# Results of the last two expert blocks of a mixture layer brought to their tokens by weighted products on TensorE

**Profile.** The page is one execution under the profiler, slowest core; times in us unless marked ns, Lnnn a source line. Parts: engine busy times, 40 slices in busy tenths (PEclk is TensorE's granted clock), DMA queues, the critical chain, the costliest instruction groups (busy, mean ns, idle before and its releaser), DMA issues.

```text
span 1964.3 us, 28061 instructions
## 1 busy us (share of the span) xinstructions
PE 1880.5 (96%) x11704; PEld 1321.5 (67%) x11723; DVE 719.6 (37%) x1227; ACT 633.3 (32%) x1034; POOL 66.9 (3%) x136
## 2 busy tenths in 40 slices
PE   5999999979999999999999999999999999899998
PEld 2888785323334888785333335767699989689998
DVE  4593513000003593513000003304255567646554
ACT  2325401111113325401111112032144446645443
POOL 0000001101001000001101001000000000000000
PEclk9999999999999999999999999999999999999999
DMA  9669854999975665853999957779955533434440
GB/s 388 275 258 381 343 215 163 427 428 427 427 310 224 272 258 217 331 226 149 425 429 427 423 202 294 304 313 420 404 205 190 193 128 109 160 139 156 188 171 21
DMA packets 52736, 541.12 MB, mean 275 GB/s; under 512 B 6816, under 2 KB 11168, under 8 KB 21664
## 3 DMA queue, kind: packets, MB, share of 16 engines
q1 hardware_dynamic: 42656, 505.66, 63.7%
q0 software_dynamic: 9984, 34.09, 4.6%
HBM read 589.53 MB, written 29.62 MB: 315 GB/s over the span
## 4 chain that ended last, share of the span: by engine, by line
PE 79%; DMA 8%; DVE 7%; ACT 2%; issue 2%; DVEq 1%; SPq 0%; POOL 0%; POOLq 0%; ACTq 0%
PE bank L1285 14%; PE bank L983 10%; PE bank L946 9%; PE bank L947 9%; PE bank L948 9%; PE bank L1309 7%; DMA ring<-in_w_up 5%; PE bank L993 3%; PE bank L1471 3%; PE bank L1111 2%; PE bank L1398 1%; DMA ring<-in_ada 1%; PE bank L1419 1%; DMA ring<-in_lru_w_out 1%; DVE h_t L2248 1%
## 5 line engine op out<-in xcount | busy, mean ns | idle before, releaser
L946 PE MATMUL bank<-split_x,split_w 128*128 128x256 f32 x1024 | 290.0, 283 | 2.3 <-DVE split_w L2565 2.3
L947 PE MATMUL bank<-split_x,split_w 128*128 128x256 f32 x1024 | 289.8, 283 | 0.0
L948 PE MATMUL bank<-split_x,split_w 128*128 128x256 f32 x1024 | 289.8, 283 | 0.0
L2447 DVE TENSOR_TENSOR hidden<-cqkv,bank 128x256 f32<-128x256 f32 x46 | 19.4, 422 | 520.5 <-ACT cqkv L1789 520.5
L946 PEld LDWEIGHTS bank<-split_x,split_w 128*128 128x128 f32 x1024 | 196.6, 192 | 3.3 <-DVE split_w L2565 3.3
L947 PEld LDWEIGHTS bank<-split_x,split_w 128*128 128x128 f32 x1024 | 196.6, 192 | 0.0
L948 PEld LDWEIGHTS bank<-split_x,split_w 128*128 128x128 f32 x1024 | 196.6, 192 | 0.0
L2565 DVE TENSOR_TENSOR split_w<-ring,split_w 128x1024 fp32r<-128x1024 f32 x128 | 156.3, 1225 | 92.6 <-ACT split_w L1902 92.6
L1902 ACT ACTIVATE split_w<-ring 128x1024 fp32r<-128x1024 f32 x128 | 133.7, 1049 | 92.1 <-PE bank L948 91.4
L946 PE MATMUL bank<-hx_hi,ring_lo 128*128 128x256 f32 (+1 forms) x528 | 151.9, 288 | 0.8 <-DVE ring_lo L2275 0.8
L947 PE MATMUL bank<-hx_lo,ring_lo 128*128 128x256 f32 (+1 forms) x528 | 149.2, 283 | 0.0
(11 more groups left out here) (381 smaller groups left out, 2622.5 us busy)
## 6 DMA issues: line engine op xcount, KB each, us to landing
ring<-in_ada SPq DMA_DIRECT2D x48, 2048.0 KB, 11.5
ring<-in_w_down SPq DMA_DIRECT2D x32, 2048.0 KB, 17.0
ring<-in_w_gate SPq DMA_DIRECT2D x32, 2048.0 KB, 13.5
ring<-in_w_up SPq DMA_DIRECT2D x32, 2048.0 KB, 18.7
ring<-in_mlp_w SPq DMA_DIRECT2D x32, 2048.0 KB, 7.8
ring<-in_w_in SPq DMA_DIRECT2D x16, 2048.0 KB, 11.5
mix<-in_w_gate SPq DMA_DIRECT2D x14, 2048.0 KB, 15.7
mix<-in_w_up SPq DMA_DIRECT2D x14, 2048.0 KB, 20.4
```

What stands on the lines that cost most here:

```text
L946: pe.matmul(out, hi, x_hi, start=start, stop=False, **kw)
L947: pe.matmul(out, hi, x_lo, start=False, stop=False, **kw)
L948: return pe.matmul(out, lo, x_hi, start=False, stop=stop, **kw)
```

**Old kernel.**

| | us |
|---|---|
| median of 3 runs | 1965.71 |
| lowest and highest | 1965.56, 6713.94 |
| profiled execution, its own time | 1965.89 |
| profiled execution, span | 1964.3 |
| TensorE busy in the span | 1880.5 (96%) |
| VectorE, ScalarE, GpSimd busy | 719.6, 633.3, 66.9 |
| DMA, mean | 275 GB/s |

**Reference program.**

```python
def grouped_moe(h, w_router, router_bias, w_gate, w_up, w_down):
    ...
    _, eidx = lax.top_k(masked, TOP_K)                      # TOP_K = 2
    sel = jnp.take_along_axis(scores, eidx, axis=-1)
    w = sel / sel.sum(-1, keepdims=True)
    combine = (jax.nn.one_hot(eidx, N_EXPERTS, dtype=jnp.float32) * w[..., None]).sum(-2)
    y = jnp.zeros(t.shape, jnp.float32)
    for e in range(N_EXPERTS):
        he = jax.nn.silu(t @ w_gate[e]) * (t @ w_up[e])
        y = y + combine[:, e:e + 1] * (he @ w_down[e]).astype(jnp.float32)
    return y.astype(h.dtype).reshape(B, S, D)

# in each layer:  x = x + g2 * grouped_moe(h, ...), then the next layer's norm of x
```

**Change tried.** Blocks 21 and 22 are no longer stored and gathered. A matrix `share` (tokens by 128 result rows) with the routing weight where a token's chosen row is one of theirs, and zero elsewhere, is built on VectorE ahead of the block loop and transposed on TensorE and copied by ScalarE behind block 2. The results of the two blocks share two tiles of 128 rows, and eight products with `shareT` add them to the transposed sums of the other rows. Those other rows are gathered after the store of block 20; the products that transpose them stand ahead of (half 0) and behind (half 1) the down products of block 22. ScalarE weights the gathered halves before it copies block 22's result. The 47 and 4 filler products are gone.

```diff
-STORES = [len(range(i, NB, 2)) for i in range(2)]
+STORES = [len(range(i, NB - 2, 2)) for i in range(2)]
+WEIGHTED = 2
...
+        share = view(mix, 14720, TT, 2 * P)
+        shareT = view(mix, 14720 + TT * 2 * P, 2, T)
+        y_banks = [5, 6, 7, 1]
...
# TensorE, down products
+                            at = CAP * (1 - g if n == NB - 1 else g)
...
+                    if n == WEIGHTED:
+                        pe.wait_ge(MV.sem, MV.at("shares", l))
+                        for i in range(2):
+                            for t in range(TT):
+                                ins = pe.transpose(banks[7][:, T * i + P * t:T * i + P * t + P],
+                                                   share[:, t, P * i:P * i + P], ident)
+                        ins.then_inc(MP.sem, MP.one("shares"))
...
+                def earlier_results(t):
+
                     pe.wait_ge(MV.sem, MV.at(f"y{t}", l))
                     for k in range(KT):
-                        ins = pe.transpose(banks[k // 2][...], ys[:, t, P * k:P * k + P], ident)
+                        pe.matmul(y_of(k)[:, P * t:P * t + P], ys[:, t, P * k:P * k + P], ident,
+                                  start=(t == 0 and k % 2 == 0), stop=True, skip_group_check=True)
+
+                hidden_rows(NB - 1)
+                earlier_results(0)
+                down(NB - 1)
+                earlier_results(1)
+                pe.wait_ge(MA.sem, MA.at(f"out{NB - 1}", l))
+                for k in range(KT):
+                    ins = pe.matmul(y_of(k), outs[k // 4][:, P * (k % 4):P * (k % 4) + P], shareT[:, k // 4, :],
+                                    start=False, stop=True, skip_group_check=True)
+                    if k % 2:
+                        ins.then_inc(MP.sem, MP.one(f"yT{k // 2}"))
...
# GpSimd
-                while done < NB:
+                while done < NB - 2:
                     store(done)
                     done += 1
...
# ScalarE
+                def last_out(n):
+
+                    act.wait_ge(MP.sem, MP.at(f"d{n}", l))
+                    for i in range(2):
+                        act.wait_ge(out_stored[i], (l + 1) * (32 * STORES[i]))
+                    for i in range(2):
+                        rows_ = slice(CAP * (i + n - (NB - 2) & 1), CAP * (i + n - (NB - 2) & 1) + CAP)
+                        ins = act.activation(outs[i][rows_, :], banks[2 + n % 2][rows_, :], ACT.Copy)
+                    ins.then_inc(MA.sem, MA.one(f"out{n}"))
...
-                    if n:
+                    if n == NB - 1:
+                        last_out(n - 1)
+                    elif n:
                         expert_out(n - 1)
...
                 hidden_rows(NB - 1)
-                expert_out(NB - 1)
-                act.preload_act_table_set(LN_EXP)
                 for t in range(TT):
                     act.wait_ge(ys_full[t], l * 32 + 32)
                     act.activation(ys[:, t, :], ys[:, t, :], ACT.Copy, scale=wts[:, t:t + 1])\
                         .then_inc(MA.sem, MA.one(f"y{t}"))
+                last_out(NB - 1)
+                act.preload_act_table_set(LN_EXP)
...
# VectorE, behind "one hot"
+                for i in range(4):
+                    ts(numbers[:, CAP * i:CAP * i + CAP], count[:, 0:CAP], float(last_rows[(i + 1) // 2 % 2]), None, ALU.add)
...
+                for t in range(TT):
+                    ts(share[:, t, :], numbers, at[:, t:t + 1], wts[:, t:t + 1], ALU.is_equal, ALU.mult)
+                    ts(second[:, t, :], numbers, at[:, TT + t:TT + t + 1], wts[:, TT + t:TT + t + 1], ALU.is_equal, ALU.mult)
+                dve.drain()
+                tt(share, share, second, ALU.add).then_inc(MV.sem, MV.one("shares"))
```

More of the change, by code:

```diff
@@ L400, in moe_steps @@
         act += [f"hT{n - 1}"] * (n > 0) + [f"sg{n}"] + pair + [f"out{n - 1}"] * (n > 0)
+        if n == WEIGHTED:
+            pe.append("shares")
+            act.append("shares")
     pe += [f"hT{NB - 1}", f"d{NB - 1}"]
-    act += [f"hT{NB - 1}", f"out{NB - 1}"]
-    return pe + four("yT"), act + ["y0", "y1"], [f"h{n}" for n in range(NB)] + ["y0", "y1"]
+    act += [f"hT{NB - 1}", "y0", "y1", f"out{NB - 1}"]
+    return pe + four("yT"), act, ["shares"] + [f"h{n}" for n in range(NB)] + ["y0", "y1"]
 MOE_PE, MOE_ACT, MOE_DVE = moe_steps()
@@ L1308, in down @@
                         for g in range(2):
-                            ins = pe.matmul(banks[2 + n % 2][CAP * g:CAP * g + CAP, :],
+                            at = CAP * (1 - g if n == NB - 1 else g)
+                            ins = pe.matmul(banks[2 + n % 2][at:at + CAP, :],
                                             hTs[n % 2][:, k % 2, CAP * (k // 2):CAP * (k // 2) + CAP],
@@ L1329, in _ @@
+                y_of = lambda k: banks[y_banks[k // 2]][:, T * (k % 2):T * (k % 2) + T]
+                def earlier_results(t):
                     pe.wait_ge(MV.sem, MV.at(f"y{t}", l))
                     for k in range(KT):
[L1331 to L1334, removed]
+                        pe.matmul(y_of(k)[:, P * t:P * t + P], ys[:, t, P * k:P * k + P], ident,
+                                  start=(t == 0 and k % 2 == 0), stop=True, skip_group_check=True)
@@ L1336, in _ @@
                 for k in range(KT):
                     if k % 2 == 0:
-                        keep_busy(pe, banks[6], 2)
+                        keep_busy(pe, banks[4], 2)
                         pe.wait_ge(AC.sem, AC.at(SQ0[k // 2], l))
-                    ins = pe.matmul(banks[7][:, 0:T], ones, h_t[:, k, :], start=(k == 0), stop=(k == KT - 1))
+                    ins = pe.matmul(banks[0][:, 0:T], ones, h_t[:, k, :], start=(k == 0), stop=(k == KT - 1))
                 ins.then_inc(PE.sem, PE.one("next norm"))
@@ L1404, in _ @@
                 lru_input("gelu", 3, i)
-            outs = [r_job(f"out{i}") for i in range(4)]
-            for b in outs:
+            r_outs = [r_job(f"out{i}") for i in range(4)]
+            for b in r_outs:
                 pe.matmul(b[:, :], zeros[:, 0:P], zeros[:, :], start=True, stop=True, skip_group_check=True)
@@ L1418, in _ @@
                     for k in range(n):
-                        ins = pe.matmul(outs[o // 2][:, T * (o % 2):T * (o % 2) + T], wo[:, k, P * o:P * o + P],
+                        ins = pe.matmul(r_outs[o // 2][:, T * (o % 2):T * (o % 2) + T], wo[:, k, P * o:P * o + P],
                                         gelu[:, 4 * u + k, :], start=False, stop=False, skip_group_check=True)
@@ L1570, in _ @@
                            heads(as_f32(zeros[:, :]), pieces)).then_inc(cleared, 16)
-            pieces = CAP * XB * D // (P * T)
-            pool.dma_start(y_rows[CAP * NE:, :].rearrange("r d -> (r d)").rearrange("(p a n) -> p a n", p=P, n=T),
+            pieces = CAP * (XB + 1) * D // (P * T)
+            pool.dma_start(y_rows[CAP * (NE - 1):, :].rearrange("r d -> (r d)").rearrange("(p a n) -> p a n", p=P, n=T),
                            heads(as_f32(zeros[:, :]), pieces)).then_inc(cleared, 16)
@@ L1810, in _ @@
                         token_rows(PAIR_BEHIND[n])
-                    if n:
+                    if n == NB - 1:
+                        last_out(n - 1)
+                    elif n:
                         expert_out(n - 1)
+                    if n == WEIGHTED:
+                        act.wait_ge(MP.sem, MP.at("shares", l))
+                        act.activation(shareT, banks[7][:, :].rearrange("p (i t) -> p i t", i=2), ACT.Copy)\
+                            .then_inc(MA.sem, MA.one("shares"))
                 hidden_rows(NB - 1)
-                expert_out(NB - 1)
-                act.preload_act_table_set(LN_EXP)
                 for t in range(TT):
@@ L1823, in _ @@
                 act.wait_ge(PE.sem, PE.at("next norm", l))
-                rstd(act, banks[7], rs[:, 0, :], D).then_inc(AC.sem, AC.one("next norm"))
+                rstd(act, banks[0], rs[:, 0, :], D).then_inc(AC.sem, AC.one("next norm"))
             def norm_act(A, V, Pj, bank, sq, name, ready):
@@ L2442, in _ @@
                 ins.then_inc(DV.sem, DV.one("one hot"))
+                numbers = krs[:, 0:2 * P]
+                last_rows = [CAP * (NE - 1), CAP * (NE + XB - 1)]
+                for i in range(4):
+                    ts(numbers[:, CAP * i:CAP * i + CAP], count[:, 0:CAP], float(last_rows[(i + 1) // 2 % 2]), None, ALU.add)
+                dve.drain()
+                second = view(mix, 14720 + TT * 2 * P, TT, 2 * P)
+                for t in range(TT):
+                    ts(share[:, t, :], numbers, at[:, t:t + 1], wts[:, t:t + 1], ALU.is_equal, ALU.mult)
+                    ts(second[:, t, :], numbers, at[:, TT + t:TT + t + 1], wts[:, TT + t:TT + t + 1], ALU.is_equal, ALU.mult)
+                dve.drain()
+                tt(share, share, second, ALU.add).then_inc(MV.sem, MV.one("shares"))
                 def hidden(n):
@@ L2457, in _ @@
                         dve.wait_ge(MP.sem, MP.at(f"yT{k // 2}", l))
```

(2 more changed lines are left out.)

**Estimate beforehand.** A serial tail at each mixture layer's end, not TensorE's products, was taken to set the time. The first add 8.1 us earlier, less about 1.1 for the norm's sums, leaves 7.0 in each of two layers: 14 us, 1952 us, range 1946 to 1960.

**After the run.** Run time stayed within half a per cent, down by 0.31%.

| | before | after |
|---|---|---|
| median, us (11 runs of each, together) | 1965.58 | 1959.23 |
| lowest to highest, us | 1963.45 to 1967.53, and one run of 6713.94 | 1956.46 to 1961.41 |
| ratio of after to before, 95% interval | | 0.9969 [0.9959, 0.9978] |
| profiled execution, its own time, us | 1965.89 | 1961.15 |
| profiled execution, span, us | 1964.3 | 1959.6 |

The kernel became 6.4 us faster (0.3%, and the interval leaves out 1); 14 had been forecast, and 1959.2 lies in the stated range (1946 to 1960) near its upper end.

The account below looks back on a forecast made before the run.

Parts of the forecast that it names:

- the serial tail: At each mixture layer's end: last down products end at 605.7 us, first add to `x_t` starts 14.6 us later.
- the store of block 20 would land 3 us after its issue: Before the gather: store issued at 591.1 us, gather starts near 594.1, its halves land near 600.5 and 603.8.
- ScalarE's order: After block 21: two half-partition copies (0.60 us each), hidden rows (0.4), weighting half 0 (1.15), ending at 603.9 us.
- eight transposing products (1.1): On TensorE after about 4 us idle: half 0's gathered rows take 1.1 us, ahead of block 22's down products (3.7).
- products of half 1: On TensorE after block 22's down products: hidden by the last copy, 1.2 us.
- hold the norm's sums back by 1.1 us: After the first add: the remaining six new products (2.6 us) delay the norm's sums by about 1.1 us.
- building and transposing `share`: Beside the first blocks, where weight transfers are waited for: nothing counted.
- The first add to `x_t`: At the first mixture layer's end: starts near 612.2 us instead of 620.3, 8.1 us earlier.
- The two mis-sized terms: At the layer's end: half 0's transposing products at 1.1 us, and half 1's hidden by the last copy of 1.2.

**Why the direction was right and only half of the gain came.**

The main cause of the gain: the gather of the tokens' rows, which used to follow the last expert block, now runs beside that block. In the best order tried, holding the gather back behind the last block's products cost 23.0 us (1950.4 to 1973.3 us). The two tails grew by 25 us in it, of which 4.8 were transposing products at a lowered clock; the other 20 are more than the change gained in any form tried (at most 16.2, from 1966.6 to 1950.4).

The main cause of the missing half: the transposing products of the gathered rows' first half (half 0, the first 128 tokens), forecast at 1.1 us, took 3.6. They were written in a form that needs two instructions for a block, and they ran at a lowered clock behind a wait in which TensorE had no work. With filler products in that wait and the one-instruction transpose form the kernel took 1952.5 us, where 1952 had been forecast.

The forecast knew the order that put this length on the path: half 0's products stand ahead of the last block's down products on TensorE. These started 7.6 us behind block 21's; with the two exchanged they started 1.7 us behind them, and the kernel took 1950.4 us instead of 1959.2, in the two-instruction form and without filler in the wait.

Point by point, for the first mixture layer:

- That the serial tail, not TensorE's work, sets the time there: right. Tails shorter by 7.5 us in sum made the kernel faster by 6.4.
- That the store of block 20 would land 3 us after its issue, and the gather start near 594.1 us of the span and land by 603.8: right; the gather started at 594.7, 3.3 us after the store was issued, and had landed by 604.2.
- That ScalarE's order (two half copies, hidden rows, weighting) and VectorE's add would have half 0 ready at 605.2, with TensorE idle for about 4 us: right. It was ready at 605.35, and TensorE had been idle for 3.7 us. The copies of 64 partitions took 0.59 us each, like one of 128.
- **The step that failed:** that TensorE, idle for about 4 us, then does "eight transposing products (1.1)". They took 3.58 us. The 1.1 fits the old transposes, 1.09 us for eight blocks; the change writes them as plain float32 products with the identity, two instructions for a block instead of one, which is 1.98 to 2.05 us at full clock. The other 1.5 us are the clock: the change also took out the 47 fillers (products on zeros) that had kept TensorE at work, and behind the 3.7 us without work the granted clock was 0.58 and then 0.50, so mostly 1.2 GHz. The forecast saw the idle time and did not price what follows it. With 17 fillers put back in the wait and nothing else changed, the same products took 2.05 us and the kernel 1955.5 us.
- That the products of half 1 (the other 128 tokens) would hide behind the last copy (1.2 us): wrong by the same form. They took 1.98 us, 0.75 of it on the chain. With both the fillers and the transpose form, half 0 took 1.09, and half 1 was hidden.
- That the weighted products would hold the norm's sums back by 1.1 us: right. From the first add to `x_t` to the end of the sums it was 6.6 us before and 7.8 after.
- That building and transposing `share` would cost nothing: no cost shows. Its transposes took 0.59 us on the chain in the first layer, ahead of a transfer of weights on that chain which ended at 395.2 us of the span, against 395.0 before. Block 21's down products ended at 601.05 before and 601.36 after; in variants with the same program up to there they ended between 599.3 and 601.7, so 0.3 us is within the spread.

The first add to `x_t`, which the forecast put near 612.2 (its terms add up to 612.1), came at 615.5. The two mis-sized terms make 2.5 and 0.75 us in the first layer and as much in the second within 0.1, 6.5 us in all: the forecast's 14 less these is 7.5, which is what the two tails show (51.3 us together before, 43.8 after). A last 1 us between the tails and the median can't be settled from these runs: the medians' own interval is 3.7 us wide.

The Trainium skill (TensorE: Matmul & The Clock Gate, What's actually happening) says that the engine's default state is throttled, at 1.2 GHz, and that activity releases it to 2.4. The trace agrees, with a granted clock of 0.50 behind the idle stretch and 0.99 in the down products after it.

The Trainium skill (TensorE: Matmul & The Clock Gate, Part 4: PE-mode transpose) describes the transpose as a product with the transpose mode on that does a full 128 by 128 block in one shot. The trace agrees: eight instructions and 1.09 us for eight blocks, where plain products took sixteen and 1.98.

What also stands out is what a cure of part of this does. With the products written in the transpose form and the wait left unfilled the kernel took 1957.5 us, 1.8 less than the changed kernel and not clear of the runs' spread: half 0 shrank from 3.6 to 2.0 us, but the down products behind it took 4.3 and 5.2 us in the two layers instead of 3.6, as the low clock now fell on them.

**What to carry to other kernels.**

When a transfer is hidden beside an engine's last piece of work, look at which of the two stands first in that engine's queue: work that is ready belongs ahead of work that waits, and here that order alone was worth more (8.9 us) than the change had gained (6.4). That order together with the transpose form was not tried. When a wait loses its filler, price the work behind the wait at the clock that such a wait leaves, and take a product's length from a row of the same form, not of the operation that it replaces.

**What the runs showed of the hardware.**

In these traces the low clock was not tied to one kind of instruction: it fell on whatever came next behind the wait. In the changed kernel that was half 0's products (3.58 us, against 2.05 with the wait filled); with these in the shorter transpose form it was also the down products (4.28 us in the first layer and 5.21 in the second, against 3.64 and 3.58). Why it lasted longer in the second layer is not shown, nor whether the form has a part in it.

The low clock also returned in another place. Ahead of a stage of the second stack TensorE waits for weights, and ten fillers follow. In the chain of waits of the changed kernel, the wait (issue) and the fillers:

```profile
1278.38 2.51 issue
1280.90 3.88 PE bank L943 x10
```

The same in the kernel with 17 fillers in the wait for half 0:

```profile
1274.15 1.50 issue
1275.65 2.32 PE bank L943 x10
```

With 2.51 us of waiting the granted clock was 0.69 in the stretch from 1280 to 1284 us, and the ten fillers took 3.88 us; with 1.50 us it stayed at 1.00, and they took 2.32. Some of that comes back, since the next wait there is for a transfer (7.77 us after the first, 8.54 after the second); it is no part of the main cause, and it wasn't tried by itself.
